# An encoder block with two attentions on eight cores: fewer copied weight tiles, six buffers for x, and keys of head 1 projected in the stage of x

## The diff under test

The copied tiles go from 21 to 10 (gB 0, qB 1, vB 1, gB 1, qB 2, kB 1 and the first four of the gate stage), and after a load of the ring no copy is issued for two tiles. x has six buffers in place of three; the new three lie in `vr`. The fourth weight tile (keys of head 1) is loaded behind the scaled tile 4 in place of 13, and the first three blocks of those keys are projected in the stage of x. The unit lists of heads 0 to 2 of branch A are written out: head 0 has 13 projections in place of 17, head 1 as many as before (16), head 2 has 17 in place of 16.

```diff
@@ -26,6 +26,7 @@
 NW = 4
 NX = 7
 LEAD = 7
+NXS = 6
 NPB = 7
 LENT = {5: (("qB", 6), ("yz", 0, 0)), 6: (("gB", 6), ("ga", 0, 1))}
 
@@ -79,6 +80,19 @@
 
 
 UNITS = {
+    0: [
+        ("v", 0, 3), ("q", 0, 3), ("k", 1, 3), ("g", 0, 0), ("pv", 0), ("g", 0, 1), ("q", 1, 0), ("pv", 1),
+        ("q", 1, 1), ("g", 0, 2), ("pv", 2), ("v", 1, 0), ("v", 1, 1), ("pv", 3), ("g", 0, 3), ("pv", 4),
+        ("q", 1, 2), ("v", 1, 2), ("pv", 5)],
+    1: [
+        ("v", 1, 3), ("q", 1, 3), ("pv", 6), ("k", 2, 0), ("k", 2, 1), ("pv", 7), ("g", 1, 0), ("k", 2, 2),
+        ("pv", 8), ("g", 1, 1), ("k", 2, 3), ("pv", 9), ("q", 2, 0), ("g", 1, 2), ("pv", 10), ("v", 2, 0),
+        ("g", 1, 3), ("pv", 11), ("v", 2, 1), ("q", 2, 1), ("pv", 12), ("v", 2, 2), ("v", 2, 3), ("pv", 13)],
+    2: [
+        ("q", 2, 2), ("q", 2, 3), ("pv", 14), ("k", 3, 0), ("k", 3, 1), ("pv", 15), ("k", 3, 2), ("g", 2, 0),
+        ("pv", 16), ("k", 3, 3), ("g", 2, 1), ("pv", 17), ("q", 3, 0), ("g", 2, 2), ("pv", 18), ("v", 3, 0),
+        ("g", 2, 3), ("pv", 19), ("v", 3, 1), ("q", 3, 1), ("pv", 20), ("v", 3, 2), ("v", 3, 3), ("pv", 21),
+        ("q", 3, 2)],
     7: [
         ("kB", 0, 0), ("pv", 54), ("q", 7, 3), ("g", 7, 0), ("pv", 55), ("kB", 0, 1), ("g", 7, 1), ("pv", 56),
         ("qB", 0, 0), ("vB", 0, 0), ("pv", 57), ("kB", 0, 2), ("vB", 0, 1), ("pv", 58), ("g", 7, 2),
@@ -129,8 +143,8 @@
                    ("q", h + 1, 1), pv[6], ("v", h + 1, 2), ("v", h + 1, 3), pv[7], ("q", h + 1, 2)]
         else:
             row = UNITS[7]
-        if h == 0:
-            row = [("q", 0, 3), ("v", 0, 3), ("k", 1, 0), ("k", 1, 1), ("g", 0, 0)] + row[6:]
+        if h in UNITS:
+            row = UNITS[h]
         out.append(row)
     out += [UNITS[h] for h in range(8, 16)]
     return out
@@ -331,8 +345,8 @@
     for nb in range(NB):
         out.append(("x", nb))
         tb, r = divmod(nb, 4)
-        if tb and r < 3:
-            out.append((("k", "q", "v")[r], 0, tb - 1))
+        if tb:
+            out.append((("k", "q", "v", "k")[r], r // 3, tb - 1))
     return out + [("k", 0, 3)]
 
 
@@ -457,7 +471,7 @@
 WSLOT, WBEFORE = weight_slots()
 
 
-COPIED = [k for k in WORDER[:N_RING + NW] if k[0] in ("gB", "ga", "gb", "yz") or k[0] in ("qB", "kB", "vB") and k[1] > 0]
+COPIED = [("gB", 0), ("qB", 1), ("vB", 1), ("gB", 1), ("qB", 2), ("kB", 1)] + WORDER[N_RING:N_RING + NW]
 COPY_T0 = 4
 
 
@@ -549,7 +563,8 @@
     oag = [VR[:, h * 2048:(h + 1) * 2048] for h in range(8)]
     obg = [KX[0][1], KX[1][0], KX[1][1], QX[1], KX[0][0], VB[:, 0:2048], P2[0], P2[1]]
 
-    xs = [WTR[:, i * 4096:(i + 1) * 4096].bitcast(F32) for i in range(3)]
+    xs = [WTR[:, i * 4096:(i + 1) * 4096].bitcast(F32) for i in range(3)] \
+        + [VR[:, 6144 + i * 4096:6144 + (i + 1) * 4096].bitcast(F32) for i in range(3)]
     xb = P1
     NG = P2R.bitcast(F32)
     JX = VR[:, 0:2048]
@@ -815,10 +830,10 @@
 
         def norm_x(nb):
             ss, ln, rr = (SSQ[:, k * NB + nb:k * NB + nb + 1] for k in range(3))
-            act.wait_ge(*of("dx%d" % (nb % 3), nb))
+            act.wait_ge(*of("dx%d" % (nb % NXS), nb))
             if nb:
                 act.wait_ge(*of("nm", (nb - 1, 0)))
-            eng.activation(out=JX, in_=xs[nb % 3], func=AF.Square, accum_out=ss).then_inc(*up("nm", (nb, 0)))
+            eng.activation(out=JX, in_=xs[nb % NXS], func=AF.Square, accum_out=ss).then_inc(*up("nm", (nb, 0)))
             act.wait_ge(*of("nm", (nb, 0)))
             eng.activation(out=ln, in_=ss, func=AF.Ln, scale=1.0 / D, bias=EPS).then_inc(*up("nm", (nb, 1)))
             act.wait_ge(*of("nm", (nb, 1)))
@@ -982,11 +997,11 @@
 
         def scale_x(nb):
             dve.wait_ge(*of("dng", 0))
-            dve.wait_ge(*of("dx%d" % (nb % 3), nb))
+            dve.wait_ge(*of("dx%d" % (nb % NXS), nb))
             dve.wait_ge(*of("nm", (nb, 2)))
             if nb >= 3:
                 dve.wait_ge(*of("xt", (nb - 3, 1)))
-            eng.scalar_tensor_tensor(out=xb[nb % 3], in0=xs[nb % 3], scalar=SSQ[:, 2 * NB + nb:2 * NB + nb + 1], in1=NG,
+            eng.scalar_tensor_tensor(out=xb[nb % 3], in0=xs[nb % NXS], scalar=SSQ[:, 2 * NB + nb:2 * NB + nb + 1], in1=NG,
                                      op0=ALU.mult, op1=ALU.mult).then_inc(*up("xb", nb))
 
         def values_out(x):
@@ -1036,6 +1051,8 @@
                 queries_out(("q", 0, tb - 1))
             elif tb and r == 2:
                 values_out(("v", 0, tb - 1))
+            elif tb:
+                keys_out(("k", 1, tb - 1))
         keys_out(("k", 0, 3))
         dve.wait_ge(*of("sm", "sub08"))
 
@@ -1280,21 +1297,25 @@
         for i in range(3):
             pool.wait_ge(*of("xb", i))
             ring(i)
+        pool.wait_ge(*of("xb", 4))
+        ring(3)
         for m in range(2):
             eng.memset(KX[1][m][64:128, :], 0.0).then_inc(*up("mz", ("k1", m)))
         pool.wait_ge(*of("mz", ("k1", 1)))
         for m in range(2):
             positions(KX[1][m], kaug_d, "dk1", m)
-        pool.wait_ge(*of("xb", NB - 3))
-        ring(3)
-        at = 4
-        for n in range(4 * len(COPIED)):
-            T = COPY_T0 + n
+        at, n, rest = 4, 0, 0
+        for T in range(COPY_T0, 128):
             while WBEFORE[WORDER[at]][0] in ("k", "q", "v", "g") and DONE_ROW.get(WBEFORE[WORDER[at]] + (3,), -1) < 4 * T:
                 ring(at)
-                at += 1
-            pool.wait_ge(*of("wn", T))
-            copy_quarter(n)
+                at, rest = at + 1, 2
+            if rest:
+                rest -= 1
+            elif n < 4 * len(COPIED):
+                pool.wait_ge(*of("wn", T))
+                copy_quarter(n)
+                n += 1
+        assert n == 4 * len(COPIED)
         for i in range(at, len(WORDER)):
             ring(i)
             if WORDER[i] == ("yz", 1, 3):
@@ -1317,8 +1338,8 @@
         eng.dma_start(out=LAMV, in_=lamv_d[:, :]).then_inc(*up("dc1", 0, 16))
         eng.dma_start(out=xs[0], in_=x_d[0:128, :]).then_inc(*up("dx0", 0, 16))
         eng.dma_start(out=NG, in_=ng_d[:, :]).then_inc(*up("dng", 0, 16))
-        eng.dma_start(out=xs[1], in_=x_d[128:256, :]).then_inc(*up("dx1", 1, 16))
-        eng.dma_start(out=xs[2], in_=x_d[256:384, :]).then_inc(*up("dx2", 2, 16))
+        for nb in range(1, NXS):
+            eng.dma_start(out=xs[nb], in_=x_d[nb * 128:(nb + 1) * 128, :]).then_inc(*up("dx%d" % nb, nb, 16))
 
         def turn_values(x):
             sp.wait_ge(*of("kv", x))
@@ -1326,8 +1347,9 @@
 
         for nb in range(NB):
             sp.wait_ge(*of("xb", nb))
-            if nb + 3 < NB:
-                eng.dma_start(out=xs[nb % 3], in_=x_d[(nb + 3) * 128:(nb + 4) * 128, :]).then_inc(*up("dx%d" % (nb % 3), nb + 3, 16))
+            if nb + NXS < NB:
+                eng.dma_start(out=xs[nb % NXS], in_=x_d[(nb + NXS) * 128:(nb + NXS + 1) * 128, :]).then_inc(
+                    *up("dx%d" % (nb % NXS), nb + NXS, 16))
             if nb in (8, 12):
                 turn_values(("v", 0, nb // 4 - 2))
         turn_values(("v", 0, 2))
```

## The program it belongs to

```python
u = rms_norm(h, norm_g[l])
z = u @ w_in[l]
aq, ak, av, ag, bq, bk, bv, bg, gm = jnp.split(z, offsets, axis=-1)
...
oa = diff_attention(aq, ak, av, lam, slopes)
oa = rms_norm(oa, a_subln_g[l]) * (1.0 - lam_init)
oa = oa.transpose(0, 2, 1, 3).reshape(B, S, A_WIDTH) * jax.nn.silu(ag)
...
ob = gqa_attention(bq, bk, bv)
ob = ob.transpose(0, 3, 1, 2, 4).reshape(B, S, B_WIDTH) * jax.nn.silu(bg)
ya = oa @ w_proj_a[l]
yb = ob @ w_proj_b[l]
ga, gb = jnp.split(jax.nn.sigmoid(gm), N_BRANCHES, axis=-1)
h = h + (ga * ya + gb * yb) @ w_out[l]
```

## The kernel as it stood

| what | us |
| --- | --- |
| median of 3 runs | 2298.31 |
| the profiled execution, its own time | 2298.4 |
| span in its profile (core 5, the slowest) | 2296.9 |
| TensorE busy | 2227.6 (97%) |
| VectorE busy | 1230.9 (54%) |
| ScalarE busy | 1223.4 (53%) |
| chain that ended last: TensorE, DMA, VectorE | 86%, 4%, 4% |
| transfers from w_in to w_copy | 80 profiled issues of 128 KB, 6.1 us to landing |
| transfers from w_in to the ring | 124 of 128 KB, 6.7 us to landing |
| transfers from w_copy to the ring | 84 of 128 KB, 3.2 us to landing |

### Profiler output for the unedited kernel

How to read it: one execution, slowest core, us unless ns; L and a number is a source line. 1 busy time by engine, 2 the same in 40 slices (tenths; PEclk the granted TensorE clock), 3 DMA queues, 4 the chain that set the end, 5 groups by cost and what they waited for, 6 DMA issues and landing times.

```text
span 2296.9 us, 36716 instructions; the slowest of 8 cores (2285.8 to 2296.9 us)
## 1 busy us (share of the span) xinstructions
PE 2227.6 (97%) x11952; PEld 1134.5 (49%) x11952; DVE 1230.9 (54%) x2150; ACT 1223.4 (53%) x2380; POOL 234.8 (10%) x418
## 2 busy tenths in 40 slices
PE   4899999999999999999999999999999999999998
PEld 2454555555555555555555554444444444444443
DVE  4777777777777789667866662121212121121433
ACT  5686878778787888777888883111111111112322
POOL 3111111211110101010100001000000100000000
PEclk9999999999999999999999999999999999999999
DMA  8789899999986656798999886544455645538472
GB/s 239 156 119 137 116 136 126 133 135 123 143 120 110 110 99 118 144 163 148 162 166 170 152 157 129 83 75 70 76 83 81 104 73 83 83 61 219 138 242 102
DMA packets 611544, 291.88 MB, mean 127 GB/s; under 512 B 561904, under 2 KB 588912, under 8 KB 604704
## 3 DMA queue, kind: packets, MB, share of 16 engines
q1 hardware_dynamic: 562016, 192.19, 45.8%
q0 software_dynamic: 49344, 97.35, 27.0%
HBM read 219.55 MB, written 27.79 MB: 108 GB/s over the span
## 4 chain that ended last, share of the span: by engine, by line
PE 86%; DMA 4%; DVE 4%; issue 3%; ACT 2%; SPq 0%; DVEq 0%; ACTq 0%; POOLq 0%
PE psB L626 27%; PE psB L757 10%; PE psA L757 10%; PE psB L659 9%; PE psA L687 8%; PE psA L775 5%; PE psB L775 5%; PE psA L709 5%; PE psA L806 4%; PE psB L806 4%; DMA wr<-x 1%; DMA wt<-x 1%; ACT p L861 1%; DMA vr<-w_out 1%; DMA wt<-p 1%
## 5 line engine op out<-in xcount | busy, mean ns | idle before, releaser
L626 PE MATMUL psB<-u,wr 128*128 128x512 bf16 x3328 | 840.9, 380 | 1.8 <-ACT u L829 1.4
L861 ACT ACTIVATE p<-psA 128x1024 bf16<-128x1024 f32 x512 | 524.5, 1025 | 164.2 <-PE psA L687 92.6
L626 PEld LDWEIGHTS psB<-u,wr 128*128 128x128 bf16 x3328 | 320.5, 98 | 348.1 <-issue 7.0
L687 PE MATMUL psA<-kx,qx 96*128 96x512 bf16 (+7 forms) x1216 | 313.8, 346 | 5.1 <-ACT p L861 3.4
L861 ACT ACTIVATE p<-psA,ssq 128x1024 bf16<-128x1024 f32 x236 | 262.9, 1114 | 93.1 <-PE psA L709 89.3
L757 PE MATMUL psB<-u,wr 128*128 128x512 bf16 x1024 | 228.2, 381 | 2.6 <-DVE p L1103 2.6
L757 PE MATMUL psA<-u,wr 128*128 128x512 bf16 x1024 | 226.2, 379 | 0.0
L1265 POOL DMA_DIRECT2D wr<-w_in x189 | 105.1, 567 | 724.6 <-PE psA L757 404.2
L687 PEld LDWEIGHTS psA<-kx,qx 96*128 96x128 bf16 (+1 forms) x1216 | 117.1, 98 | 112.5 <-issue 7.2
L1055 DVE TENSOR_TENSOR p<-p 128x2048 bf16<-128x2048 bf16 x128 | 156.8, 1225 | 13.3
L757 PEld LDWEIGHTS psB<-u,wr 128*128 128x128 bf16 x1024 | 100.4, 98 | 124.6 <-issue 5.8
(11 more groups left out here) (196 smaller groups left out, 2706.3 us busy)
## 6 DMA issues: line engine op xcount, KB each, us to landing
wr<-w_in POOLq DMA_DIRECT2D x65, 512.0 KB, 5.9
wt<-x SPq DMA_DIRECT2D x16, 1024.0 KB, 7.6
wr<-w_in POOLq DMA_DIRECT2D x124, 128.0 KB, 6.7
wr<-w_proj POOLq DMA_DIRECT2D x31, 512.0 KB, 6.1
wr<-w_copy POOLq DMA_DIRECT2D x84, 128.0 KB, 3.2
w_copy<-w_in POOLq DMA_DIRECT2D x80, 128.0 KB, 6.1
u<-x SPq DMA_DIRECT2D x10, 1024.0 KB, 6.5
out<-u SPq DMA_DIRECT2D x9, 1024.0 KB, 8.6
```

The lines of the kernel that those rows point to most:

```text
L626: r = eng.matmul(PS[BANK[x]][:, :], lhsT=w[:, kc, :], rhs=u_tokens(kc, x[2] * BS, BS), start=(kc == 0), stop=(kc == KC - 1))
L687: return eng.matmul(ps[:, c0:c1], lhsT=QX[m][0:hi, q0:q0 + 128], rhs=KX[h % 2][m][0:hi, k0 + c0:k0 + c1], **flags)
L861: eng.activation(out=dst[:, half * 1024:(half + 1) * 1024], in_=pair(i), func=AF.Exp, scale=scale, accum_out=asum(T, m, half)).then_inc(*u ...
```

## Forecast, written ahead of the run

TensorE was taken as the limit in branch A's heads (99.34 of 100 us busy) and as starved in the stage of x. Terms 10.9 - 4 + 4 - 1.5 + 3 gave 12 us less: 2286 us, range 2278 to 2297.

## Measured

The edit hardly moved the run time (+0.47%).

The changed kernel takes 2312.78 us, median of 18 executions, beside 2299.74 us for the kernel before, executed 18 times as well. The ratio is 1.0047, 95% interval 1.0033 to 1.006: slower by about 11 us, where 12 us less had been forecast. (Some executions of nearly every kernel here, up to 2743 us, have one or both dies at a lower clock; the ratios leave them out, the medians don't.) The profiled execution took 2312.25 us, span 2310.7 us on core 4.

A forecast was written before the change was run, and what follows sets the result against it.

The forecast's parts named there:

- Three projections of 3.62 us leave the full stretch: Heads of branch A: three projections of keys of head 1 move to the stage of x, saving 10.9 us.
- The stage of x ends about where it did: Stage of x: projections in holes behind tiles 7, 11, 15 cost about 4 us; six x buffers give back 4 us.
- Eleven copied tiles fewer, and none beside a load, ease the transposes: Transposes: 3 us gained, bounded by ScalarE's 12.6 us of waits and 3.88 us of idle TensorE from 200 us.
- ScalarE and VectorE get close to TensorE: Head 0 of branch A: still TensorE's with 13 projections, but the others come close; 1 to 2 us taken off.
- The way to the other side: Slower case: engines lock step in stage of x, 10 us; heavier loads delay branch B transposes, 5 us; 2302 us.

## Afterwards

### Why the prediction was wrong

The forecast was 12 us less, 2286 us. The kernel became 11 us slower. The main cause is the moments at which loads of weight tiles go out. The change lets a load of 1 MB follow another after 5 to 8 us, and a transposing DMA issued up to 2.6 us before the second one can then land after 13 to 18 us in place of about 6, so that ScalarE and TensorE stand still. It did in 13 of 16 pairs of loads 4.8 us apart, in 19 of 112 pairs 6.7 to 7.8 us apart and in 2 of 176 pairs 12 to 12.5 us apart. Moving one load at the start of head 0 (the keys of head 2) back to about its old moment, with all the rest of the change in place, took the kernel from 1.0047 to 0.9999 times the kernel before, 11 us. Putting the new rule of copies alone into the kernel before made it 1.0076 times as long; with one wait added that sets its loads 12 us apart again, with the same bytes, 0.9988 times.

Point by point:

- *Three projections of 3.62 us leave the full stretch, 10.9 us.* Right. The shortest branch A of a core, from its first scores to those of branch B, was 808.4 us before; with the first three loads of head 0 spread and the later ones spaced it was 797.1 us, 11.3 us less.
- *The stage of x ends about where it did: 4 us for the projections (three times 1.5 us is rather 4.5 us), 4 us back from six buffers.* Off by 3 us. TensorE was busy for all of the 20 us from 70 us on, so earlier data could not pay there for the added work; the first scores came at 101.0 in place of 98.2 us, medians of the cores. The six buffers weren't tried alone.
- *Eleven copied tiles fewer, and none beside a load, ease the transposes: 3 us.* This is the step that failed by its sign. The forecast bounded the gain by waits of the kernel before (12.6 us of ScalarE, 3.88 us of TensorE); it didn't ask what the copies did to the moments of the loads. Each copy had a wait for a normalised tile in front of it, and that wait was the pacing. Without it two loads came 4.8 us apart in place of 12.5 near 305 us. The fewer copies by themselves were worth about the 3 us (0.9988 with the pacing kept, 0.9977 to 0.9999), but without the pacing the rule costs 17 us (0.76% of 2302 us).
- *Head 0 has 13 projections in place of 17; ScalarE and VectorE get close to TensorE and take 1 to 2 us off.* This step failed too, and in the changed kernel it is the larger part. The effect looked for wasn't the one that came, and the one that came had no term in the sum. The order of the projections is also the order in which slots of the ring come free: the last block of the keys of head 1 moved up from row 23 to row 11, and with it a fourth load into the first 18 us of the head, the very stretch in which the first tiles are turned. It left 7.3 us of holes in the mean. With the old rule of copies and the rest of the change the holes there were still 6.6 us in the mean and the ratio 1.0033, and putting off that fourth load alone gave back the 11 us above.
- *The way to the other side: the engines lock step in the stage of x, 10 us, and the heavier loads delay transposes in branch B, 5 us.* It had the kind of wait and the wrong place: the stage of x grew by 2.8 us, and from the first scores of branch B to the end the cores took 1382.6 us against 1383.1 us.

The sum by cores, in means: holes of 7.3 us at 110 to 145 us and of 4.3 us at 260 to 700 us, and the lower clock outside the holes, 2.3 us behind the first and 1.7 us behind the later ones (half the time that the records show 1.2 GHz), less 11.3 us of branch A and plus 2.8 us of the stage of x, is about 7 us; the mean span rose by 6.7 us, from 2290.5 to 2297.2 us. The rest up to the 13.8 us between the two profiled executions comes from the metric: it takes the slowest core, and the holes are uneven, 3.2 to 10.4 us in the first stretch and 0 to 13.0 us in the second.

On the clock: on the slowest core TensorE stood still from 123.1 to 132.0 us, and the grant was 0.83 from 120 to 130 us and 0.66 from 130 to 140 us; with the one load moved it stayed at 1.00 there on seven of the eight cores. The Trainium skill, "TensorE: Matmul & The Clock Gate", Part 1, says that the throttled state is the default and that activity lifts it; these rows agree. A wait on the DMA is therefore paid for twice, here by about a third as much again (2.3 us to 7.3 us).

What stays open: why one transpose among several beside such loads takes 15 us and the others 5 to 8, and why two loads with nothing between them do less harm than two that are 5 us apart, since no single packet was followed; why the same loads cost one core 3 us and another 10 us; and whether all the gain, near 2285 us, comes out when two loads near 205 us, which the added waits put 6.7 us apart (8.8 us of holes on one core), are moved as well.

### What to carry to other kernels

A statement that looks like overhead can be the pacing of something else. Before taking copies or waits out of a queue that also issues loads, list the moments of its other transfers before and after, not only the bytes. Where units of work are reordered, follow what each one frees: a slot that comes free early starts a transfer early, needed or not, and a load that is needed 60 rows later is best held until the DMAs beside it that an engine waits for are through. A wait added for pacing moves every load behind it, so look at each pair again: here it cleared the holes from 260 us on and left larger ones near 220 us. With eight cores and the slowest one counted, look at all of them: a hole on one core is the whole chip's.

### What the runs showed of the hardware

- A DMA that turns a tile of 128x2048 in bf16 landed in 4.9 us (median of three) with almost nothing beside it, and in 11.7 us beside 0.76 MB of casting loads in 16 us; single ones took 16.11, 15.67 and 15.55 us.
- The spacing of two 1 MB loads matters, but closer is not always worse. The table counts all pairs of loads whose first was issued from 130 to 650 us, on eight cores of the eight profiled kernels, and those with a transposing DMA of 13 us or more beside them. The long one (the first, where there were two) was issued 0.1 us before the second load in the pairs 4.8 us apart and 0.5 to 2.6 us before it in those 6.7 to 7.8 us apart.

| from load to load, us | pairs | with a DMA of 13 us or more |
| --- | --- | --- |
| 2.1 | 16 | 0 |
| 4.8 | 16 | 13 |
| 6.7 to 7.8 | 112 | 19 |
| 12.0 to 12.5 | 176 | 2 |

- In the old order of the units 7.5 us from load to load left holes of up to 7.4 us; 12 us, with the same bytes, left no hole over 0.9 us behind the pairs, at a mean DMA share from 200 to 225 us of 1.15 and 1.05. The mean share hardly tells them apart.
- The eight cores run the same program, and yet the same four loads at the start of head 0 left 3.2 us of holes on core 2 and 10.4 us on core 5.
